# Small input columns and sums of squares: which operand is the stationary tile

**Profiler page.** The page is one execution under the profiler, slowest core; times in us unless marked ns, Lnnn a source line. Parts: engine busy times, 40 slices in busy tenths (PEclk is TensorE's granted clock), DMA queues, the critical chain, the costliest instruction groups (busy, mean ns, idle before and its releaser), DMA issues.

```text
span 2934.3 us, 43206 instructions
## 1 busy us (share of the span) xinstructions
PE 2788.4 (95%) x15771; PEld 2337.0 (80%) x15771; DVE 1948.9 (66%) x2151; ACT 1576.2 (54%) x1592; POOL 181.6 (6%) x209
## 2 busy tenths in 40 slices
PE   6999999999999999979999999999999999999997
PEld 2576787777777777769897998799898989977996
DVE  5435676999999999964686465655446864565554
ACT  4343455787878787853555444434335554444442
POOL 0000010000000000000082000000000730000000
PEclk9899998999999999998999999999999999999999
DMA  9422446999999999953342015444534330144544
GB/s 351 169 86 87 180 157 238 384 388 388 386 388 384 388 385 389 387 213 119 141 166 97 27 55 196 176 174 163 186 140 148 144 115 30 37 179 161 206 173 179
DMA packets 78970, 613.18 MB, mean 209 GB/s; under 512 B 14977, under 2 KB 20673, under 8 KB 23778
## 3 DMA queue, kind: packets, MB, share of 16 engines
q1 hardware_dynamic: 78818, 611.09, 54.7%
HBM read 610.02 MB, written 1.05 MB: 208 GB/s over the span
## 4 chain that ended last, share of the span: by engine, by line
issue 47%; PE 34%; DVE 8%; POOL 5%; ACT 3%; DMA 2%; POOLq 0%; DVEq 0%; ACTq 0%; SPq 0%
PE psum_scalar L1736 5%; PE psum_scalar L1737 5%; DVE weight_slabs_rounded L1695 2%; PE psum_vector L533 2%; PE psum_vector L535 2%; PE psum_vector L534 2%; PE psum_scalar L533 2%; POOL arena L3307 2%; PE psum_scalar L534 2%; PE psum_scalar L535 2%; PE psum_scalar L560 2%; ACT arena_rounded L1684 2%; PE psum_vector L1709 2%; POOL arena L3310 2%; DVE weight_slabs_rounded L459 1%
## 5 line engine op out<-in xcount | busy, mean ns | idle before, releaser
L2103 DVE TENSOR_TENSOR weight_slabs_rounded<-weight_slabs,arena_rounded 128x2048 fp32r<-128x2048 f32 x208 | 477.8, 2307 | 369.4 <-ACT arena_rounded L2100 307.9
L2100 ACT ACTIVATE arena_rounded<-weight_slabs 128x2048 fp32r<-128x2048 f32 x208 | 396.1, 1913 | 424.7 <-PE psum_vector L535 270.7
L533 PE MATMUL psum_vector<-arena_rounded,arena_rounded 128*128 128x512 f32 (+3 forms) x1312 | 478.2, 364 | 19.5 <-DVE weight_slabs_rounded L2103 19.3
L533 PE MATMUL psum_scalar<-arena_rounded,arena_rounded 128*128 128x256 f32 (+1 forms) x1456 | 472.9, 325 | 21.0 <-DVE weight_slabs_rounded L2103 16.7
L1695 DVE TENSOR_TENSOR weight_slabs_rounded<-weight_slabs,arena_rounded 128x2048 fp32r<-128x2048 f32 x195 | 437.9, 2286 | 17.8 <-ACT arena_rounded L1684 9.8
L1684 ACT ACTIVATE arena_rounded<-weight_slabs 128x2048 fp32r<-128x2048 f32 x195 | 368.0, 1910 | 51.4 <-PE psum_scalar L1737 22.8
L535 PE MATMUL psum_vector<-arena_rounded,arena_rounded 128*128 128x512 f32 (+3 forms) x960 | 374.2, 390 | 0.0
L534 PE MATMUL psum_vector<-weight_slabs_rounded,arena_rounded 128*128 128x512 f32 x880 | 347.1, 394 | 0.0
L1736 PE MATMUL psum_scalar<-arena_rounded,arena_rounded 128*128 128x512 f32 x768 | 310.1, 404 | 18.6 <-DVE weight_slabs_rounded L1695 10.6
L533 PEld LDWEIGHTS psum_scalar<-arena_rounded,arena_rounded 128*128 128x128 f32 x1456 | 280.8, 193 | 52.3 <-issue 13.3
L533 PEld LDWEIGHTS psum_vector<-arena_rounded,arena_rounded 128*128 128x128 f32 (+1 forms) x1312 | 255.1, 194 | 63.0 <-DVE weight_slabs_rounded L2103 25.3
(11 more groups left out here) (487 smaller groups left out, 4697.2 us busy)
## 6 DMA issues: line engine op xcount, KB each, us to landing
weight_slabs<-in_layer_slabs SPq DMA_DIRECT2D x103, 2048.0 KB, 7.7
weight_slabs<-in_expert_slabs SPq DMA_DIRECT2D x195, 1024.0 KB, 8.1
arena<-in_expert_slabs SPq DMA_DIRECT2D x96, 1024.0 KB, 7.8
weight_slabs<-in_mixer_slabs SPq DMA_DIRECT2D x32, 2048.0 KB, 7.4
weight_slabs<-in_layer_slabs SPq DMA_DIRECT2D x6, 1024.0 KB, 5.5
arena<-in_mem SPq DMA_DIRECT2D x3, 1024.0 KB, 12.5
arena<-in_b_gate SPq DMA_DIRECT2D x6, 512.0 KB, 8.2
constants<-in_constants SPq DMA_DIRECT2D x1, 1025.0 KB, 5.5
```

Source lines behind the costliest of these rows:

```text
L533: pe.matmul(out, left[0], right[0], start=start, stop=False)
L2100: e.activation(fr(high), low, ACT.Copy).then_inc(S("weights_high"), 1)
L2103: e.tensor_tensor(fr(low), low, fr(high).bitcast(F32), ALU.subtract).then_inc(S("weights_split"), 1)
```

**Old kernel.**

- time, median of 3 runs: 2934.35 us (2933.24 to 2938.81)
- the profiled execution's span: 2934.3 us
- TensorE busy (matmul): 2788.4 us, 95%
- VectorE busy: 1948.9 us, 66%
- ScalarE busy: 1576.2 us, 54%
- granted TensorE clock, 1326 to 1340 us, 1340 to 1350, 1350 to 1362 (small columns, layer 1): 1.00, 0.55, 0.66
- granted TensorE clock, 1570 to 1573 us, 1573 to 1584, 1584 to 1588 (sums of squares, layer 1): 1.00, 0.51, 0.65
- granted TensorE clock, 2156 to 2180 us; 2385 to 2399 (the same two in layer 2): 0.72; 0.64

**Computes.**

```python
def l2norm(x):
    return x * lax.rsqrt(jnp.sum(x * x, axis=-1, keepdims=True) + NORM_EPS)

def second_block(x, mem, ...):
    for l in range(DEPTH_2):                                   # 2 layers
        h = rmsnorm(x, norm_mix[l])
        (dq, dk, dv, dz, db, da, sq, sk, sv, iq, ik, iw, xq, gl) = jnp.split(h @ w_in[l], split_pts, axis=-1)
        o_dn = deltanet_branch(dq, dk, dv, dz, db, da, ...)    # l2norm of q and k, 8 heads of 128; db, da: 8 columns each
        o_sa = dsa_branch(sq, sk, sv, iq, ik, iw, positions)   # ik: 64 columns, iw: 8
        o_xa = memory_branch(xq, rmsnorm(mem, norm_mem[l]), w_mem_kv[l])
        ...
```

**Change tried.** The 88 columns become the stationary tile (88 wide) and all 256 tokens move, in one PSUM tile of 88 x 256; VectorE copies it out, and two transposes turn it back to rows of tokens. It is put between the two halves of the second memory projection. The sums of squares take a stationary tile of 32 columns, of which one holds ones, so that 16 heads' sums land in four groups of 32 partitions, four heads in each; VectorE copies this tile, two transposes turn it, and the gate sums go with the transposes, behind the values of the third own head.

```diff
+    put("one_column", np.repeat((np.arange(35)[None, :] == 3) * 1.0, P, 0))
...
-                def few(bank, first, n, stride):
-
-                    w = (fr(w_few_high), fr(w_few[:]))
+                def few():
+                    pe.wait_ge(S("hT_ready"), 2 * l + 1)
+                    pe.wait_ge(S("low_written"), 6 * l + 1)
+                    w, bank = (fr(w_few_high), fr(w_few[:])), V.open()
+                    for k in range(KC):
+                        mm = product3(pe, bank[0:FEW, 0:T], part_of(w, slice(None), k), part_of(hT, slice(None), k),
+                                      start=k == 0, stop=k == KC - 1)
+                    V.close(mm)
+
+                def few_to_rows():
+                    V.copied(V.n - 1)
+                    bank = V.open()
                     for t in range(NT):
-                        for k in range(KC):
-                            mm = product3(pe, bank[:, t * stride:t * stride + n], part_of(hT, slice(None), k, slice(t * P, (t + 1) * P)),
-                                          part_of(w, slice(None), k, slice(first, first + n)), start=k == 0, stop=k == KC - 1)
-                    return mm
+                        mm = pe.transpose(bank[:, t * P:t * P + FEW], few_T[0:FEW, t * P:(t + 1) * P], ident[0:FEW, 0:FEW])
+                    V.close(mm)
...
                     pe.wait_ge(S("squares_ready"), l + 1)
+                    bank = V.open()
+                    for j in range(4):
+                        for g in range(4):
+                            b = 4 * g + j
+                            mm = pe.matmul(bank[32 * g:32 * g + 32, 0:T], const("one_column")[:, 3 - j:35 - j],
+                                           (q_squares, k_squares)[b // H2][:, b % H2, :], start=j == 0, stop=j == 3)
+                    V.close(mm)
+
+                def norms_to_rows():
                     pe.wait_ge(S("g_ready"), l + 1)
+                    V.copied(V.n - 1)
                     bank = V.open()
                     for t in range(NT):
-                        for b in range(2 * H2):
-                            at = t * 2 * H2 + b
-                            pe.matmul(bank[:, at:at + 1], (q_squares, k_squares)[b // H2][:, b % H2, t * P:(t + 1) * P], ones[:, 0:1],
-                                      start=True, stop=True)
+                        pe.transpose(bank[:, t * P:(t + 1) * P], norm_sums[:, t * P:(t + 1) * P], ident)
+                    for t in range(NT):
                         for i, lhs in enumerate((const("tri_f"), const("after"), const("chunk")[:, 0:1].broadcast_to([P, P]),
                                                  const("chunk")[:, 1:2].broadcast_to([P, P]))):
-                            at = (4 + t * 4 + i) * H2
+                            at = T + (t * 4 + i) * H2
                             mm = pe.matmul(bank[:, at:at + H2], lhs, gdec[:, t, :], start=True, stop=True)
                     V.close(mm)
...
-                project(A, memT)
-                pe.wait_ge(S("hT_ready"), 2 * l + 1)
-                pe.wait_ge(S("low_written"), 6 * l + 1)
-                V.close(few(V.open(), 0, 16, 16))
-                V.close(few(V.open(), 16, 72, P))
+                project(A, memT, few)
+                few_to_rows()
                 project(V, hT)
...
                         own_values(4 * g + h)
                         if h < 2:
                             probs_to_T(at + h + 2)
+                        elif g == 0 and h == 2:
+                            norms_to_rows()
...
-                V.give(e.tensor_copy(bat, V.take()[:, 0:32].rearrange("p (t n) -> p t n", t=NT)), wait=True)
+                V.give(e.tensor_copy(few_T[0:FEW, :], V.take()[0:FEW, 0:T]), wait=True)
+                b = V.take()
+                step(e.tensor_copy(bat, b[:, 0:T].rearrange("p (t n) -> p t n", t=NT)[:, :, 0:16]))
...
+                V.give(e.tensor_copy(norm_sums, V.take()[:, 0:T]), wait=True)
                 b = V.take()
-                step.go(ts(nrm, b[:, 0:4 * H2], EPS, None, ALU.add))
-                V.give(e.tensor_copy(scan, b[:, 4 * H2:12 * H2].rearrange("p (t i h) -> p t i h", t=NT, i=4)))
+                step.go(ts(nrm.rearrange("p (g j) -> p g j", j=4), b[:, 0:T].rearrange("p (g r) -> p g r", r=32)[:, :, 0:4],
+                           EPS, None, ALU.add))
+                V.give(e.tensor_copy(scan, b[:, T:T + 8 * H2].rearrange("p (t i h) -> p t i h", t=NT, i=4)))
```

More of the change, by code:

```diff
@@ L111 @@
                   ("solve", P * len(SOLVE)), ("thr", 1), ("eval", 1), ("bval", P), ("cg", GRP),
-                  ("c16", NE), ("freq", 24), ("half", 10), ("fold", SLOTS)):
+                  ("c16", NE), ("freq", 24), ("half", 10), ("one_column", 35), ("fold", SLOTS)):
     CONST[_name] = (_at, _n)
@@ L158 @@
 MOE_V, MOE_A, MOE_STEP = 6, 8, 8
-LAY_V, LAY_A = 131, 162
-LAY_DVE, LAY_ACT = 365, 96
+LAY_V, LAY_A = 132, 162
+LAY_DVE, LAY_ACT = 366, 96
 MEMORY_BANKS = 4
+FEW = 88
 MEMORY_AT = 63
@@ L291, in build @@
         x = room(0, NT, D)
-        small = sb("small", [P, 800])
+        small = sb("small", [P, 780])
         col = [0]
@@ L1993, in build @@
         nfin = room(72, D)
-        w_few, w_few_high = both("w_few", [P, KC, 88], KC * 88), room(101, KC, 88)
+        norm_sums = room(104, T)
+        w_few, w_few_high = both("w_few", [P, KC, FEW], KC * FEW), room(101, KC, FEW)
+        few_T = room(26, T)
         col[0] = 34 + 2 * KC
@@ L2015, in build @@
         ang, turns, pos = sb("angles", [P, NT, 24]), sb("turns", [P, NT, 24]), sb("positions", [P, NT], I32)
-        posf, halves = sb("positions_f", [P, NT]), sb("halves", [P, 32])
+        posf, halves = sb("positions_f", [P, NT]), sb("halves", [P, 16])
         LS = len(LAY_SLABS)
@@ L2947, in vec_layers @@
                 e.sem_inc(S("bat_ready"), 1)
-                b = V.take()
                 for t in range(NT):
+                    key, weight = b[:, t * P + 16:t * P + 16 + IDXD], b[:, t * P + 16 + IDXD:t * P + FEW]
                     for i in range(2):
-                        step.go(e.tensor_copy(ik[:, t, i * IDXD:(i + 1) * IDXD], b[:, t * P:t * P + IDXD]))
-                    ins = ts(iw[:, t, :], b[:, t * P + IDXD:t * P + IDXD + IDXH], IDXH ** -0.5 * IDXD ** -0.5, None, ALU.mult)
+                        step.go(e.tensor_copy(ik[:, t, i * IDXD:(i + 1) * IDXD], key))
+                    ins = ts(iw[:, t, :], weight, IDXH ** -0.5 * IDXD ** -0.5, None, ALU.mult)
                     if t == 0:
```

**Effect.** Run time went down by 1.7%.

The changed kernel takes 2886.06 us (median of 4 runs, 2882.35 to 2889.43), the kernel before, on the same chip, 2936.58 us (4 runs, 2933.24 to 2939.01). The ratio is 0.9832 with a 95% interval of 0.9817 to 0.9846, so it is faster by 1.5 to 1.8%, 45 to 54 us. The profiled execution after has a span of 2886.0 us, 48.3 us less than the 2934.3 us of before.

What follows compares the result with a forecast made beforehand. TensorE was taken to set the pace where the change acts. Savings of 28.8 us (small columns) and 18 us (sums of squares), together 47, less 5 for waits, leave 42: 2892 us, 8 times in 10 between 2881 and 2909.

Steps and rivals of the forecast that it cites:

- The direction: Whole kernel: chances 0.94 faster, 0.04 the same, 0.02 slower.
- the two causes: At both changed places: the number of matmuls with hardly any moving columns, and the clock falling to half under them.
- one price: Sums of squares: sixteen calls of two passes over 256 columns, taken at half of 7.4 us, 3.7 us.
- the engine of a wait: Behind the sums of squares: VectorE waits for the turned sums until the third head's values are done.
- the loss that was taken off for waits: Waits that open further on, VectorE's for the turned sums named, put at 5 us off the 47 us saved.
- The small columns were put at 28.8 us: Small columns, both layers: 24 products cost 2.9 us, two turns with handover 0.5 us; saves 15.2 and 13.6 us.
- the sum that was made: Sums of squares, new cost: products 3.7 us, gate sums 2.0, turns 0.3; saves some 9 us a layer, 18 in all.
- The strongest way to a slower kernel: Dense products behind both places run at 0.43 us each, VectorE's splits stall TensorE; near 2942 us; chance of slower 0.02.

**Why the prediction was right, and where its steps missed.**

The forecast was 2892 us, 42 us less, and the kernel takes 2886 us, 50.5 us less than the kernel before on the same chip. The direction, the two causes and the range hold; one price and the engine of a wait don't, and the loss that was taken off for waits did not come on top.

The main cause is TensorE's time at two places where it sets the pace. Before, the small columns took 96 matmuls with 16 or 72 moving columns, the sums of squares 32 with one moving column (each of these is two passes in the trace, in the new form too), each with a full 128 x 128 stationary tile to load; and under both the granted clock fell to 1.2 GHz while TensorE was busy without a gap. After, the same sums need 24 and 16 products of 256 columns. The stages that hold them are 15.7 and 14.1 us shorter (small columns) and 7.8 and 8.9 us shorter (sums of squares), 46.5 us of the 48.3 us by which the profiled execution is shorter.

The small columns were put at 28.8 us and gave 29.8. Every part stood: 24 products 0.12 us apart, VectorE's copy hidden behind the second half of the memory product, and no new wait. Two of its sizes were a little off: the next product starts 0.1 us after the two turns, where 0.5 us was put, and the old products of layer 2 took 15.3 us, where 15.5 was read. That the fall of the clock was a cost of its own is shown, not only argued. With the 96 old products kept and merely spread among dense ones, the clock stayed at 2.4 GHz, each product cost 0.11 us instead of the 0.21 us at the lower clock, and the stages were 7.8 and 6.1 us shorter. So 13.9 of the 29.8 us is the clock, and what is left, 15.9 us, goes to the smaller number of products. For the sums of squares no run divides the gain in this way.

The sums of squares were put at 18 us and gave 16.7, but not by the sum that was made (whose terms add up to 9.6 and 9.4 us, 19.0 rather than 18). The products were priced at 3.7 us, by neighbours that overlap two at a time; they take 1.9 us, since four run at once. The Trainium skill says this of column tiles ("TensorE: Matmul & The Clock Gate", Part 3, Packing small matmuls): products whose outputs lie in different groups of 32 partitions run side by side. The trace agrees: four start within about 20 ns, the next four 216 ns later, and with the four of one group put in a row the same 32 passes took 4.6 us. That they are 1.8 us shorter than priced brought nothing, however. TensorE now arrives too early for ScalarE, whose copies out of PSUM stand behind the softmax of four heads, and waits 2.7 us; in layer 1 the clock also falls behind this wait, to 0.66 from 1565 to 1570 us. With the slower order the wait was gone, the clock stayed up, and the stage took 50.7 instead of 51.8 us in layer 1 and the same 50.8 against 50.7 us in layer 2.

The step that failed is therefore the one on what waits open further on. The forecast took 5 us off for them and named VectorE, which waits for the turned sums. VectorE does wait longer there, 7.3 us instead of 3.5 in layer 1, but TensorE has no new wait for VectorE in this stage. The new wait is for ScalarE, 2.7 us a layer, 5.4 us in both: right in size, wrong in engine. It opens because the products are shorter than priced, by 1.8 us a layer, so it takes up time that the forecast had not counted as saved: with the slower products there was no such wait, and the stages still gave 8.9 and 8.8 us. That a loss of 5 us taken off and a saving of 3.6 us left out partly cancel is luck. By the forecast this part was to give 18 less 5 us, 13; it gave 3.7 us more. The small columns gave 1.0 us more than forecast, and the stages without a changed product another 1.8 us, which makes the 48.3 us of the profiled execution out of the forecast's 41.8. The 2.2 us from there to the 50.5 us between the medians are the difference between one profiled pair and several runs.

What stays open is small: between the two places each layer is 1.7 and 1.4 us longer than before, and the clock is 0.87 from 1440 to 1450 us in layer 1 and 0.83 from 2230 to 2240 us in layer 2, behind a wait of 2.6 us that both kernels have, where the kernel before kept 1.00 in the same places. With the small columns alone in their new form, layer 1 showed this too, and layer 2 did not (1.00, and 178.6 us as before). Why the clock falls behind the same wait in one run and not in another was not tried.

The strongest way to a slower kernel was that the narrow stationary tiles keep the clock low. They don't: through the 88-column products and through the 32-column ones the granted clock is 1.00 in both layers.

**What to carry to other kernels.**

Where a matmul has few moving columns, price it by its start-to-start distance, and let the narrow side be the stationary tile: here a product with 16 or 72 moving columns cost 0.11 us at full clock, and one with 256 columns of tokens 0.12 us. Read the granted clock of such a stretch as well as its busy share: TensorE was busy without a gap and yet at half speed, which was nearly half of what the small columns' new form gained. And once a stage's products are short, look at who frees the PSUM banks behind them before making them shorter still: 1.9 or 4.6 us made no difference here.

**What the runs showed of the hardware.**

- Products of 16 and of 72 moving columns cost the same, 0.11 us at 2.4 GHz and 0.21 us at 1.2 GHz. The Trainium skill ("TensorEngine Tiling (Array Packing)", Instruction Overhead) says that a matmul with one moving column takes as long as one with 60; the trace agrees in kind, and here 16 and 72 columns cost the same, with a new 128 x 128 stationary tile for each product.
- A stretch of such products, with the first dense ones behind them, had the granted clock at 0.50 for 17 us with TensorE busy in all of it; with three products of 512 columns behind every six of them it stayed at 1.00.
- Passes of plain 32-bit floats over 256 columns start about 216 ns apart on one group of columns, whether the stationary tile has 128 columns or 32, and four groups of 32 take them at the same time.
